# Scoring heads of a small and a large token block alternately in sparse attention

**Trace summary.** How to read it: one execution, slowest core, us unless ns; L and a number is a source line. 1 busy time by engine, 2 the same in 40 slices (tenths; PEclk the granted TensorE clock), 3 DMA queues, 4 the chain that set the end, 5 groups by cost and what they waited for, 6 DMA issues and landing times.

```text
span 1688.6 us, 22666 instructions
## 1 busy us (share of the span) xinstructions
PE 1633.9 (97%) x8238; PEld 1359.3 (80%) x8238; DVE 1209.8 (72%) x1594; ACT 722.8 (43%) x1388; POOL 878.3 (52%) x678
## 2 busy tenths in 40 slices
PE   7998899988999999999999999999999999999997
PEld 6886778776788888899888888877888888887886
DVE  6864678876878877356456446888887878798965
ACT  5114678876233234134223214444444444453444
POOL 3333445443433343312324543589988887789841
PEclk9999999999999999999999999999999999999999
DMA  5130110100111114234100331245443444784432
GB/s 191 62 125 26 51 38 26 39 26 26 50 51 50 50 43 158 88 126 150 38 25 26 119 131 63 87 150 179 170 157 127 171 138 150 275 300 148 140 110 100
DMA packets 80331, 176.47 MB, mean 105 GB/s; under 512 B 7836, under 2 KB 24412, under 8 KB 80096
## 3 DMA queue, kind: packets, MB, share of 16 engines
q1 hardware_dynamic: 67944, 135.71, 23.6%
q10 hardware_dynamic: 12280, 39.34, 6.2%
HBM read 136.21 MB, written 38.81 MB: 104 GB/s over the span
## 4 chain that ended last, share of the span: by engine, by line
PE 53%; DVE 15%; POOL 13%; ACT 9%; issue 8%; DMA 1%; ACTq 0%; POOLq 0%; DVEq 0%; SPq 0%
PE ps L1112 13%; PE ps L1116 13%; PE ps L1115 13%; DVE x_t L3036 4%; PE ps L1312 3%; POOL sum_s L1023 2%; ACT x_t L2217 2%; POOL w_lo L1017 2%; POOL w_lo L1073 2%; DVE x_t L3065 2%; POOL spare_lo L1073 1%; POOL s_new L1043 1%; ACT pt_hi L1892 1%; PE ps L1334 1%; ACT probs L1872 1%
## 5 line engine op out<-in xcount | busy, mean ns | idle before, releaser
L1112 PE MATMUL ps<-h_hi,w_hi 128*128 128x512 f32 x1060 | 418.0, 394 | 4.0 <-ACT p_sum L2186 2.4
L1116 PE MATMUL ps<-h_hi,w_lo 128*128 128x512 f32 x1060 | 413.7, 390 | 0.0
L1115 PE MATMUL ps<-h_lo,w_hi 128*128 128x512 f32 x1060 | 413.5, 390 | 0.0
L922 POOL TENSOR_TENSOR w_hi<-w_raw,ones 128x1024 fp32r<-128x1024 f32 x52 | 108.3, 2082 | 496.6 <-PE ps L1112 475.0
L1112 PEld LDWEIGHTS ps<-h_hi,w_hi 128*128 128x128 f32 x1060 | 199.5, 188 | 52.1 <-ACT p_sum L2186 8.6
L1116 PEld LDWEIGHTS ps<-h_hi,w_lo 128*128 128x128 f32 x1060 | 199.3, 188 | 42.0
L1115 PEld LDWEIGHTS ps<-h_lo,w_hi 128*128 128x128 f32 x1060 | 199.6, 188 | 39.6
L961 POOL TENSOR_SCALAR probs<-probs,nsa_inv,gate_sig 128x640 f32<-128x640 f32 (+7 forms) x128 | 100.2, 783 | 154.8 <-DVE nsa_inv L2606 154.4
L3036 DVE SCALAR_TENSOR_TENSOR x_t<-ps,par,x_t 128x1023 f32<-128x1023 f32 x84 | 107.7, 1283 | 72.7 <-ACT x_t L2217 71.3
L927 POOL TENSOR_TENSOR w_lo<-w_raw,w_hi 128x1024 fp32r<-128x1024 f32 x52 | 139.1, 2675 | 4.0
L2389 DVE TENSOR_TENSOR pt_lo<-ps,pt_hi 128x512 fp32r<-128x512 f32 (+6 forms) x148 | 101.7, 687 | 50.8 <-ACT pt_hi L1892 48.2
(11 more groups left out here) (412 smaller groups left out, 4071.6 us busy)
## 6 DMA issues: line engine op xcount, KB each, us to landing
w_raw<-in_w_tiles SPq DMA_DIRECT2D x109, 512.0 KB, 3.2
w_raw<-in_w_tiles SPq DMA_DIRECT2D x55, 256.0 KB, 3.0
s_new<-in_w_tiles SPq DMA_DIRECT2D x44, 256.0 KB, 4.2
z_dram<-x_t ACTq DMA_DIRECT2D x21, 512.0 KB, 2.9
b<-z_dram SPq DMA_DIRECT2D x33, 256.0 KB, 3.6
q_st<-q_dram SPq DMA_DIRECT2D x64, 128.0 KB, 2.9
x_dram<-x_t ACTq DMA_DIRECT2D x14, 512.0 KB, 2.8
t_dram<-t_new ACTq DMA_DIRECT2D x22, 256.0 KB, 5.1
```

Source lines behind the costliest of these rows:

```text
L922: pool.tensor_tensor(w_hi[s][:, :], w_raw[s][:, :], ones[:, :].to_broadcast([P, KT * P]), ALU.mult).then_inc(w_hi_made.sem, w_hi_made.up())
L1112: ins = mm(out_ap, whi, x_hi, start=first, stop=False)
L1115: mm(out_ap, whi, x_lo, start=False, stop=False)
L1116: return mm(out_ap, wlo, x_hi, start=False, stop=last)
```

**Timings so far.**

| what | value |
|---|---|
| median of 3 runs | 1691.22 us (1690.03 to 1695.54) |
| the profiled execution | 1690.4 us |
| its span | 1688.6 us |
| PE (TensorE matmul) busy | 1633.9 us (97%) |
| DVE (VectorE) busy | 1209.8 us (72%) |
| POOL (GpSimd) busy | 878.3 us (52%) |
| ACT (ScalarE) busy | 722.8 us (43%) |

**Task.**

```python
def block(qb):                                     # 8 blocks of 128 tokens
    p_c = masked_softmax(einsum('tghd,cgd->tghc', qg, kc), mask_c)      # compressed keys
    ...
    s_s = einsum('tghd,tgkpd->tghkp', qg, kg)                           # selected keys
    p_s = masked_softmax(s_s, mask_s)
    ...
    p_w = masked_softmax(einsum('tghd,wgd->tghw', qg, kw), mask_w)      # window of 512
    ...
    o = gb[..., 0:1] * o_c + gb[..., 1:2] * o_s + gb[..., 2:3] * o_w
```

**Modification.** The heads are scored in the order of a table `HEAD_AT`, in which the heads of job 2n (a small token block) and of job 2n + 1 (a large one) stand largely alternately. Turning and summing keep the order of the parts. What was counted by `GH * part` is now counted by `SCORED_BY[part]`, the number of heads scored when the part is complete. The second key group's jobs are put in another order, so that there too the smaller block comes first in each pair; the last job is block 7 where it was block 0. The assignment of banks, buffers and engines, and the number and shape of all instructions of the attention, stay.

```diff
-JOB_BLOCKS = [(0, i) for i in (0, 7, 1, 6, 2, 5, 3, 4)] + [(1, i) for i in (4, 3, 5, 2, 6, 1, 7, 0)]
+JOB_BLOCKS = [(0, i) for i in (0, 7, 1, 6, 2, 5, 3, 4)] + [(1, i) for i in (3, 4, 2, 5, 1, 6, 0, 7)]
...
+def scoring_order():
+
+    order = [(0, hd) for hd in range(GH)] + [(1, 0)]
+    job_part = lambda job, n: (2 * job + n // GH, n % GH)
+    for small in range(0, PARTS // 2, 2):
+        large, after = small + 1, small + 2
+        places = [(small, 5), (large, 0), (small, 6), (large, 1), (small, 7), (large, 2), (large, 3), (large, 4), (after, 0),
+                  (large, 5), (after, 1), (large, 6), (after, 2), (large, 7), (after, 3), (after, 4)]
+        order += [job_part(job, n) for job, n in places if job < PARTS // 2]
+    assert sorted(order) == [(s, hd) for s in range(PARTS) for hd in range(GH)]
+    return order
+
+
+HEAD_AT = scoring_order()
+SCORED_BY = [max(j for j, x in enumerate(HEAD_AT) if x[0] == s) + 1 for s in range(PARTS)]
...
@@ nsa_order
-            if kind == "p" and (GH * s + GH + SCALE_LAG > j or turned + GH * P > scored - T_LAG):
+            if kind == "p" and (SCORED_BY[s] + SCALE_LAG > j or turned + GH * P > scored - T_LAG):
...
@@ the load of the queries
                 if job >= 2:
-                    head_scored.n = 2 * GH * (job - 1)
+                    head_scored.n = SCORED_BY[2 * (job - 2) + 1]
                     sp.wait_ge(head_scored.sem, head_scored.value())
...
@@ score_head
-                s, hd = j // GH, j % GH
+                s, hd = HEAD_AT[j]
...
@@ turn_block
                     if a == 0:
-                        pe.wait_ge(probs_scaled.sem, GH * (s + 1))
+                        pe.wait_ge(probs_scaled.sem, SCORED_BY[s])
                     for hd in range(GH):
-                        at_p = P_AT[GH * s + hd] + a * P
+                        at_p = P_AT[s, hd] + a * P
...
@@ the squares of the outputs
-                    square_outputs(1, TT)
+                    square_outputs(0, TT - 1)
...
-            square_outputs(0, 1).then_inc(ssq_ready.sem, ssq_ready.up())
+            square_outputs(TT - 1, TT).then_inc(ssq_ready.sem, ssq_ready.up())
```

More of the change, by code:

```diff
@@ L130, in probs_places @@
 def probs_places():
-    at, free, spans, top = [], [], [], 0
+    at, free, spans, top = {}, [], [], 0
     for j in range(HEADS):
-        n = part_cols(j // GH)
+        s = HEAD_AT[j][0]
+        n = part_cols(s)
         if top + n > P_COLS:
@@ L138, in probs_places @@
         spans = [x for x in spans if not (x[0] < top + n and x[1] > top)]
-        spans.append((top, top + n, END_STEP[j // GH] + 1))
-        at.append(top)
+        spans.append((top, top + n, END_STEP[s] + 1))
+        at[HEAD_AT[j]] = top
         free.append(max(old, default=0))
@@ L153, in nsa_order @@
         while done < P_FREE[j]:
+            assert STEPS[done][0] == "o" or SCORED_BY[STEPS[done][1]] <= j
             turned += STEPS[done][0] == "p" and GH * P
@@ L157, in nsa_order @@
         order.append(("s", j))
-        _, _, br, _, n = part_of(j // GH)
+        _, _, br, _, n = part_of(HEAD_AT[j][0])
         scored += n * P + DH * br
@@ L610, in scores_at @@
         def scores_at(j):
-            return (FIRST_BANK + 2 * j) % 4 * HALF + BANK_B * part_of(j // GH)[2]
+            return (FIRST_BANK + 2 * j) % 4 * HALF + BANK_B * part_of(HEAD_AT[j][0])[2]
         def key_half(src, br):
@@ L955, in _ @@
             for j in range(HEADS):
-                _, i, br, _, n = part_of(j // GH)
-                h = GH * part_of(j // GH)[0] + j % GH
+                s, hd = HEAD_AT[j]
+                g, i, br, _, n = part_of(s)
+                h = GH * g + hd
                 n *= P
                 pool.wait_ge(sums_inverted.sem, sums_inverted.next())
-                row = probs[:, P_AT[j]:P_AT[j] + n]
+                row = probs[:, P_AT[s, hd]:P_AT[s, hd] + n]
                 ins = pool.tensor_scalar(row, row, nsa_inv[:, j % 8, br:br + 1],
@@ L963, in _ @@
                 if br == 1:
-                    row = probs[:, P_AT[j] + n:P_AT[j] + n + seen_cmp(i)]
+                    row = probs[:, P_AT[s, hd] + n:P_AT[s, hd] + n + seen_cmp(i)]
                     ins = pool.tensor_scalar(row, row, nsa_inv[:, j % 8, 0:1],
@@ L1864, in exp_head @@
             def exp_head(j):
-                _, i, br, _, n = part_of(j // GH)
+                _, i, br, _, n = part_of(HEAD_AT[j][0])
+                at_p = P_AT[HEAD_AT[j]]
                 n *= P
@@ L1871, in exp_head @@
                 scores, w = scores_at(j), seen_cmp(i)
-                ins = f(probs[:, P_AT[j]:P_AT[j] + n], ps_flat[:, scores:scores + n], ACT.Exp,
+                ins = f(probs[:, at_p:at_p + n], ps_flat[:, scores:scores + n], ACT.Exp,
                         bias=nsa_shift[:, j % 8, br:br + 1], accum_out=nsa_sums[:, j % 8, br:br + 1])
                 if br == 1:
-                    ins = f(probs[:, P_AT[j] + n:P_AT[j] + n + w], ps_flat[:, scores - w:scores], ACT.Exp,
+                    ins = f(probs[:, at_p + n:at_p + n + w], ps_flat[:, scores - w:scores], ACT.Exp,
                             bias=nsa_shift[:, j % 8, 0:1], accum_out=nsa_sums[:, j % 8, 0:1])
@@ L2600, in invert_sums @@
             def invert_sums(j):
-                br = j // GH % 2
+                br = HEAD_AT[j][0] % 2
                 dve.wait_ge(head_exped.sem, j + 1)
@@ L2664, in _ @@
                 if n == LAST_STEP:
-                    assert JOB_BLOCKS[-1][1] == 0
+                    assert JOB_BLOCKS[-1][1] == TT - 1
                     dve.wait_ge(t("block_summed").sem, SUMS_BY[LAST_STEP])
                     dve.wait_ge(block_low.sem, OUT_STEP[-2] + 1)
-                    square_outputs(1, TT)
+                    square_outputs(0, TT - 1)
                 low_block(n)
```

**After the run.** New time over old: 1.0144, so slower.

The changed kernel takes 1716.85 us (median of 5 runs, 1715.07 to 1718.41) against 1691.22 us (median of 5 runs, 1690.03 to 1695.54): 1.0144 times the time before, 95% interval 1.0132 to 1.0155, or 25.6 us more. The profiled execution took 1715.07 us, with a span of 1713.2 us.

The account below looks back on a forecast made before the run. TensorE was taken to bound the scoring stage, busy 259.1 of 284 us. Gains of 7 and 3 us less costs of 2 and 1 us gave 7 us less: 1684 us, range 1676 to 1693.

Parts of the forecast that it names:

- Alternation gives each large head's reduce and exp a small head's slot; half of 14.7 us of waits back.: Scoring stage, about 143 to 427 us: about half of three TensorE waits for an exp would be saved, 7 us.
- spreads turning more evenly: Scoring stage: alternating large and small heads would distribute the turning of probabilities more evenly; no size of its own.
- Steadier work returns half of the clock's 5.7 us: TensorE in the scoring stage: steadier work would recover about half the cost of a 0.98 mean clock, 3 us.
- A large job at the end leaves 2 us more.: After the last score: a large last job leaves more blocks to turn, costing an estimated 2 us.
- The query loads cost 1 us: Query loads: only three small heads between release and need, formerly eight; 5.3 us of loading mostly covered, costing 1 us.
- the slower case: Scoring stage: query waits at six large jobs, 14 us, plus ring-forced turning, give about 1697 us; slower by over 0.3%: 0.17.

**Why the prediction was wrong.**

The forecast was 1684 us, faster, with 1676 to 1693 as the range; the kernel took 1716.85 us, 1.0144 times the time before (1.0132 to 1.0155).

**The main cause.** ScalarE writes the probabilities of a head into a ring of 63 x 128 columns, and its columns are free again when TensorE has turned (transposed) the last block of its part, a group of four heads. Turning is also TensorE's filler: it is what lies between two scores while the exp of an earlier head still holds the score banks. Alternating the heads keeps two parts half scored at once, the ring runs out of room, and turning is forced in clumps, with stretches of scores between them that have no filler. In the stage of scoring and turning, TensorE's idle time rose from 26.8 to 44.2 us, and its busy time by 8.7 us at a lower granted clock. The order of work, which the program fixes ahead, has 50 heads with no block turned since the head before where it had 30, and TensorE's idle time before these heads went from 12.8 to 30.0 us. It has 28 blocks that are turned only because the ring has no room, where it had 12.

Three measurements tie this to the ring. With a window of 256 tokens, which leaves out 18 key blocks, the ring forces almost as few blocks in the alternating order as in the grouped one (11 and 9), and the two took 1669.72 and 1668.93 us. Cutting the ring from 63 to 58 x 128 columns in that alternating kernel brought it to 1690.93 us. The grouped kernel, with the full window and the ring cut in the same way, took 1712.21 us, 19.5 us more than before, with no head moved. So alternation costs 25.6 us where it makes the ring run short, and neither costs nor gains anything measurable where it does not.

**"Alternation gives each large head's reduce and exp a small head's slot; half of 14.7 us of waits back."** This step, the largest term of the sum (7 us), failed, and in its direction. All waits of scores for an exp rose from 17.7 us (the 14.7 us are three rows of these) to 30.9 us. I counted the slots between two large heads and not what lay in them. A small head covers little: at 411.5 us it took TensorE some 0.5 us, while the maximum took 1.1 to 1.2 us and the exp with the reading of its sum 1.2 us, and TensorE stood for 2.51 us. What can cover the rest is turned blocks, at 0.6 us and two products of 0.4 to 0.5 us each, and six of them (one of outputs) had been turned in a row just before. The prediction took their spread for granted ("spreads turning more evenly"), without a count, though the rule that places them and the ring's size stood in the code. The count says the opposite: heads with three or more blocks turned just before went from 10 to 21.

**"Steadier work returns half of the clock's 5.7 us", a gain of 3 us.** The sign was wrong too: the work was not steadier. Time at 1.2 GHz in the stage rose from 13.7 to 34.1 us and busy time from 262.6 to 271.3 us for the same matmuls. With the ring short the mean clock was 0.96 in the grouped kernel (40.8 us idle) and 0.95 in the alternating one with the short window (40.9 us idle), and 0.97 to 0.98 in the two with the short window and the whole ring (27.8 and 28.2 us idle). The tie is loose: with the new order of the jobs alone, heads kept together, it was 0.96 at 28.2 us idle (263.8 us busy of 292.0). The Trainium skill, in "TensorE: Matmul & The Clock Gate", section Terms, puts the penalty at the throttled time times one minus the granted share. By that the 20.4 us more at 1.2 GHz would cost 10.2 us, an estimate; the trace has 8.7 us more busy time, which agrees roughly: TensorE was idle for 4.3 of the 34.1 us. What the lower clock would cost with the idle time held the same was not measured.

**"A large job at the end leaves 2 us more."** Neither shown nor refuted. From the last score to the end of the last product the time went from 19.8 to 20.1 us. But the kernel before had 4.5 of its 19.8 us at 1.2 GHz and the changed one none, so up to about 2 us may be hidden (half of the 4.5 us, an estimate). The new order of the jobs alone took 1693.38 us against 1692.72 us, with an interval from 1.4 us less to 2.4 us more. Either way the term is not the 25.6 us.

**"The query loads cost 1 us", and 14 us in the slower case.** The three small heads between release and need were enough in the changed kernel: a load reached the buffer in a median of 3.0 us, where the 64 loads of the kernel before took 2.9 us, and no row shows TensorE waiting for it. The margin is thin, though: in the alternating kernel with the window of 256 TensorE stood for the queries once, for 1.7 us. The slower case (about 1697 us, with a chance of 0.17 for anything slower) had the right word in its last clause, the longer life of the probabilities in the ring, but gave the larger price, 14 us, to the queries. The clause also looked for the ring's price in the wrong place, in turning that waits for a part just scored: that wait is 0.5 us in the trace. The price was paid mainly at the scores.

**Interleaving as such.** The Trainium skill, in "Perfetto Trace Analysis", section Optimization Strategy, says that where the most-contended engine changes from one regime of a kernel to the next, interleaving the regimes may improve performance. That is the idea of this change; here it brought nothing even with the shorter window (0.8 us apart). A likely reason, not tested, is that turning already lay between the scores of either size. The same section says that repeated bubbles on the engine that should be saturated can mean that there isn't enough SBUF or PSUM for the next tile. The grouped kernel with its ring cut by 5 x 128 columns agrees: TensorE's idle time in the stage went from 26.8 to 40.8 us.

**What stays open.** The most direct test, a larger ring with the full window, was not run: the ring ends 576 bytes short of the memory that the kernel uses. One more block of 128 columns would fit and changes nothing in the counts; for more, the tensors around it would have to move. Counted in the fixed order with no limit on the ring, heads with no block turned since the one before would be 37 alternating against 26 grouped, so part of the unevenness, parts being completed later, would remain. How the 25.6 us divide between this and the ring was not measured. Letting a part be turned one head sooner, which works on that part, did not help: 1719.44 us, with 8.5 us of waits for GpSimd's scaling where there were 0.5. Nor was the grouped kernel run with both the shorter window and the smaller ring. The granted clock's part, 8.7 us of busy time, came with the idle time, and why it fell where it did is not shown.

**What to carry to other kernels.**

When an order of work is changed, count what lies between two uses of the same buffer in the new order, and how long the intermediate results now live; a ring that was just large enough for results finished in a row can be too small when two groups of them are half done at once. Where one engine has filler work that must stay behind its producer, gaps come when that filler runs dry; here its spread mattered more than the mix of sizes. To test such a cause, shrink the buffer in the old order and relieve it in the new one, and run all four combinations of order and buffer at one size of the work.

**What was not expected of the hardware.**

The granted clock fell in a stage in which TensorE is busy for 86% of the time: 34.1 of 315.5 us were at 1.2 GHz, in seven stretches, where the kernel before had three. From 380 to 400 us of the changed kernel the mean granted clock was 0.74 with TensorE 16.96 us busy of 20, so a high busy share in a slice doesn't mean that the clock held: matmuls at half clock fill the time too.
